# A two-layer encoder on one core: first loads, cross attention's output and the ends of the dense mixer reordered

## The edit

Five places are altered.

- First loads: the identity, x in two halves of columns and the first gain go first on the sync queue, and the weights wait for the first half of x. The other constants follow the first weight unit; the bias table goes on ScalarE's queue. In layer 0, TensorE transposes the first half, multiplies one piece, then transposes the second half. The bias products stand behind PB's first piece.
- Cross attention: the second half of the weighted values is made after one piece of XO's first block, where it was made after two. The high copy of the next input's first half waits for XO's second piece only.
- Dense first block: the eight pieces go by row halves (gate, gate, up, up; then again), and the loads with them. ScalarE's order of work here is as before.
- Last down-projection: it goes by halves of output columns. It waits for the low part of the hidden values only ahead of its second pass.
- Into layer 1: after the first column half is added to x, its gain and transposes are done ahead of the last piece of the down-projection.

```diff
         def dense_pe(pe, turn_rest, turn_next):
-            def piece(p, jobs, half=None):
+            def piece(p, jobs, half=None, hidden=None):
...
+                if hidden is not None:
+                    for t in range(NT):
+                        pe.wait_ge(high_copied, at("hi", hidden, "hid", t))
                 for hi, lo, c, b, st, en in jobs:
                     wh = whi[:, p % PIECE_SLOTS, 512 * c:512 * c + 512]
                     pe.matmul(bank[b][:, :], hi, wh, start=st, stop=False)
...
+                if hidden is not None:
+                    for t in range(NT):
+                        pe.wait_ge(dve_freed[t], at("lo", hidden, "hid", t))
...
+            def gate_up_first(g, p):
+                for b0, reader in ((0, "act"), (2, "dve")):
+                    for t in range(NT):
+                        fill(pe, b0 + t, reader)
+                for n_, (b0, i) in enumerate(((0, 0), (0, 1), (2, 0), (2, 1), (0, 2), (0, 3), (2, 2), (2, 3))):
+                    if n_ == 2:
+                        turn_rest()
+                    columns(p + n_, b0, i, None if b0 else i // 2)
+                    if i == 3:
+                        same(g, "GU"[b0 // 2])
...
-            def down(g, p, last):
-                for t in range(NT):
-                    pe.wait_ge(dve_freed[t], at("lo", g, "hid", t))
+            def down(g, p):
                 for i in range(4):
...
+            def down_last(g, p):
+                for c in range(2):
+                    for n_ in range(2):
+                        if c and n_:
+                            turn_next()
+                        piece(p + 2 * c + n_, [(hidT_hi[:, t, 2 * n_ + k], hidT_lo[:, t, 2 * n_ + k], k, 4 + 2 * t + c, False, n_ == 1 and k == 1)
+                                               for k in range(2) for t in range(NT)], None, None if c or n_ else g)
+                    same("dense", "out", c)
...
+        def dense_out(dve, c):
+            dve.wait_ge(piece_used, at("dense", "out", c))
+            cs = slice(512 * c, 512 * c + 512)
             for t in range(NT):
-                for c in range(2):
...
         def _(sp):
-            sp.dma_start(onehot_sb[:, :], onehot)
-            sp.dma_start(table_sb[:, :], a["rel_bias"])
-            sp.dma_start(x[:, :, :], a["x"].rearrange("b (t p) d -> p (b t) d", p=P))
-            sp.dma_start(cst[:, :], consts)
+            sp.dma_start(ident, consts[:, C_IDENT:C_IDENT + P])
+            sp.dma_start(x[:, :, 0:512], x_in[:, :, 0:512])
+            sp.dma_start(gain[0][:, :], a["norm_mix"][0].partition_broadcast(P))
+            sp.dma_start(x[:, :, 512:1024], x_in[:, :, 512:1024])
+            sp.wait_ge(x_loaded[0], at("x_in", 0))
...
+                    if n == 1:
+                        sp.dma_start(cst[:, C_IDENT + P:], consts[:, C_IDENT + P:])
...
-            dense_gu(0, U0)
+            dense_gu(0, U0, halves=(0, 0, 1, 1), sides=(0, 1, 0, 1))
...
         def _(act):
+            act.dma_start(onehot_sb[:, :], onehot)
+            act.dma_start(table_sb[:, :], a["rel_bias"])
...
-                sp_.through(l, "PA", 0)
-                to_high(l, "T1", hT_hi)
-                norm_sums(l, "mix", x, merged)
+                sp_.upto(l, "PA", 0, -1)
+                to_high(l, "T1", hT_hi, (0,))
+                sp_.upto(l, "PA", 0, 0)
+                to_high(l, "T1", hT_hi, (1,))
                 if l == 0:
                     act.wait_ge(bias_stored, at("bias_stored"))
                     act.dma_start(bias_rows[:, :, :], ...)
+                sp_.through(l, "PA", 0)
...
+                norm_sums(l, "mix", x, merged)
...
+                act.wait_ge(piece_used, at("used", blocks[(l, "XO", 1)].piece0 + 1))
+                to_high(l, "T3", hT_hi, (0,))
                 act.wait_ge(piece_used, at("lin", l, "XO", 1, 1))
-                to_high(l, "T3", hT_hi, (0,))
...
         def _(pe):
-                turn_all(l, "T1", h, norm_ready, lambda q, t: (l, "mix", "h", q, t))
-                linear(l, "PA", 0, hT_hi, hT_lo, "T1")
+                if l == 0:
+                    turn_all(l, "T1", h, norm_ready, lambda q, t: (l, "mix", "h", q, t), (0,))
+                linear(l, "PA", 0, hT_hi, hT_lo, "T1", last=1)
+                turn_all(l, "T1", h, norm_ready, lambda q, t: (l, "mix", "h", q, t), (1,))
+                linear(l, "PA", 0, hT_hi, hT_lo, "T1", first=1)
                 linear(l, "PA", 1, hT_hi, hT_lo)
+                linear(l, "PB", 0, hT_hi, hT_lo, last=1)
                 if l == 0:
+                    pe.wait_ge(consts_loaded, at("consts"))
                     pe.wait_ge(bias_loaded, at("bias_rows"))
...
-                linear(l, "PB", 0, hT_hi, hT_lo, last=1)
...
-                linear(l, "XO", 0, hT_hi, hT_lo, "X", "pv", last=2)
+                linear(l, "XO", 0, hT_hi, hT_lo, "X", "pv", last=1)
                 weigh_x(0, 1)
                 weigh_x(1, 1)
-                linear(l, "XO", 0, hT_hi, hT_lo, "X", "pv", first=2)
+                linear(l, "XO", 0, hT_hi, hT_lo, "X", "pv", first=1)
...
         def _(dve):
                 if l == 0:
-                    dve.wait_ge(x_loaded, at("x_in"))
-                dve.wait_ge(gain_loaded[0], at(l, "mix", "gain"))
-                for q in range(2):
+                    dve.wait_ge(first_gain_loaded, at(l, "mix", "gain"))
+                    for q in range(2):
+                        dve.wait_ge(x_loaded[q], at("x_in", q))
+                        for t in range(NT):
+                            times_gain(l, "mix", q, t)
+                sp_.upto(l, "PA", 0, -1)
+                to_low(l, "T1", hT_hi, hT_lo, (0,))
+                if l:
+                    dense_out(dve, 1)
                     for t in range(NT):
-                        times_gain(l, "mix", q, t)
+                        times_gain(l, "mix", 1, t)
+                sp_.upto(l, "PA", 0, 0)
+                to_low(l, "T1", hT_hi, hT_lo, (1,))
...
+                to_low(l, "T3", hT_hi, hT_lo, (0,))
                 add_to_x(l, "XO", 1, 0)
-                to_low(l, "T3", hT_hi, hT_lo, (0,))
...
                     dense_dve(dve, sp_)
+                    dense_out(dve, 0)
+                    dve.wait_ge(gain_loaded[0], at(1, "mix", "gain"))
+                    for t in range(NT):
+                        times_gain(1, "mix", 0, t)
```

More of the change, by code:

```diff
@@ L418, in trunk @@
         vector_step = sem("vector_step")
-        x_loaded = sem("x_loaded")
-        x_settled = sem("x_settled")
+        x_loaded = [sem(f"x{q}_loaded") for q in range(2)]
+        ident_loaded = sem("ident_loaded")
+        first_gain_loaded = sem("first_gain_loaded")
         y_normed = sem("y_normed")
@@ L621, in half_sq, with dense_pe @@
             return stats[:, c:c + 1]
-        def dense_pe(pe, turn_rest):
+        def dense_pe(pe, turn_rest, turn_next):
             def turn_hidden(g, ready):
@@ L652, in piece, with columns, gate_up @@
                 ins.then_inc(piece_used, mark(piece_used, "used", p))
-            def columns(p, b0, i, first=None):
-                piece(p + i, [(hT_hi[:, 2 * i + c, t * P:(t + 1) * P], hT_lo[:, 2 * i + c, t * P:(t + 1) * P], c, b0 + t,
+            def columns(p, b0, i, half=None):
+                piece(p, [(hT_hi[:, 2 * i + c, t * P:(t + 1) * P], hT_lo[:, 2 * i + c, t * P:(t + 1) * P], c, b0 + t,
                                i == 0 and c == 0, i == 3 and c == 1) for c in range(2) for t in range(NT)],
-                      None if first is None else i // 2)
-            def gate_up(g, p, between=None):
+                      half)
+            def gate_up_first(g, p):
[8 more added lines that the diff above has]
+                        same(g, "GU"[b0 // 2])
+            def gate_up(g, p, between):
                 for b0, reader in ((0, "act"), (2, "dve")):
@@ L664, in gate_up @@
                     for i in range(4):
[L665 to L668, removed]
+                        columns(p + 2 * b0 + i, b0, i)
+                        if b0 and i == 1:
                             turn_hidden(g, between)
                     same(g, "GU"[b0 // 2])
-            def down(g, p, last):
-                for t in range(NT):
-                    pe.wait_ge(dve_freed[t], at("lo", g, "hid", t))
+            def down(g, p):
                 for i in range(4):
-                    piece(p + i, [(hidT_hi[:, t, i], hidT_lo[:, t, i], c, 4 + 2 * t + c, False, last and i == 3)
-                                  for c in range(2) for t in range(NT)])
-            gate_up("dense first", P0)
+                    piece(p + i, [(hidT_hi[:, t, i], hidT_lo[:, t, i], c, 4 + 2 * t + c, False, False)
+                                  for c in range(2) for t in range(NT)], None, None if i else g)
+            def down_last(g, p):
[6 more added lines that the diff above has]
+                    same("dense", "out", c)
+            gate_up_first("dense first", P0)
             pe.wait_ge(expert_step, at("dense", "zero"))
@@ L686, in dense_pe @@
```

(83 more changed lines are left out.)

## The computation

```python
for layer in range(2):
    h = rms_norm(x, norm_mix[layer])
    parts = split(h @ w_in[layer])              # columns PA, PB, PC and three gates
    merged = sum(sigmoid(gate[m]) * (mixer_m(parts) @ w_branch[layer, m]) for m in "ABC")
    x = x + merged @ w_out[layer]
    x = x + memory_cross_attention(rms_norm(x, norm_xa[layer]), rms_norm(mem, norm_mem[layer]),
                                   xa_wq[layer], xa_wkv[layer], xa_wo[layer])
    hf = rms_norm(x, norm_ffn[layer])
    if layer == 0:                               # dense, 3584 hidden columns
        g, u = split(hf @ w_gu)
        x = x + (silu(g) * u) @ w_down
    else:
        x = x + top2_of_8_experts(hf)            # the same form, for each of 8 experts
return rms_norm(x, final_norm)
```

## Baseline

| | |
|---|---|
| time, median of 3 runs | 2062.62 us (2062.03 to 2064.29) |
| profiled execution, its own time | 2064.47 us |
| profiled execution, span from first to last instruction | 2062.7 us |
| mean granted clock of TensorE | 0.986 |
| TensorE matmul, busy | 1968.2 us (95%) |
| TensorE weight load, busy | 1618.3 us (78%) |
| VectorE, busy | 1553.6 us (75%) |
| ScalarE, busy | 1291.3 us (63%) |
| GpSimd, busy | 110.0 us (5%) |
| chain that ended last | TensorE 88%, VectorE 4%, ScalarE 3%, DMA 2% |

### Its profile

One profiled execution on the slowest core, in us unless ns is written; L12 is line 12 of the kernel. 1 busy time (PEld: TensorE's weight loads), 2 busy tenths in 40 slices (PEclk: granted clock), 3 DMA queues, 4 the chain that ended last, 5 costly groups with the idle time before them and its releaser, 6 DMA issues.

```text
span 2062.7 us, 28183 instructions
## 1 busy us (share of the span) xinstructions
PE 1968.2 (95%) x9434; PEld 1618.3 (78%) x9434; DVE 1553.6 (75%) x1753; ACT 1291.3 (63%) x1663; POOL 110.0 (5%) x98
## 2 busy tenths in 40 slices
PE   6998999999998988999889999999999999999998
PEld 5876778788887876778768888888888888888886
DVE  4776675554555776675579899898989989899897
ACT  3545654444443544654368787887778878778785
POOL 1131100000000131100000000000000000000000
PEclk9999999999999999999989999999999999999999
DMA  8342554455553342454359999999999999999994
GB/s 269 122 173 83 184 195 142 140 205 182 200 178 129 112 164 102 166 192 156 120 203 373 342 360 366 331 363 331 367 356 346 369 328 365 352 355 367 328 371 161
DMA packets 227907, 513.04 MB, mean 249 GB/s; under 512 B 8208, under 2 KB 19280, under 8 KB 227840
## 3 DMA queue, kind: packets, MB, share of 16 engines
q1 hardware_dynamic: 223584, 502.51, 68.2%
q0 software_dynamic: 2160, 7.52, 1.2%
q10 hardware_dynamic: 2096, 2.12, 0.3%
HBM read 511.05 MB, written 1.07 MB: 248 GB/s over the span
## 4 chain that ended last, share of the span: by engine, by line
PE 88%; DVE 4%; ACT 3%; issue 2%; DMA 2%; POOL 0%; SPq 0%; DVEq 0%; ACTq 0%; POOLq 0%
PE bank L824 15%; PE bank L830 15%; PE bank L825 15%; PE bank L1604 7%; PE bank L1610 7%; PE bank L1618 7%; PE bank L641 4%; PE bank L651 4%; PE bank L647 4%; PE bank L1631 2%; DVE wlo L470 2%; PE bank L776 2%; PE bank L792 2%; ACT whi L467 1%; PE bank L1653 1%
## 5 line engine op out<-in xcount | busy, mean ns | idle before, releaser
L470 DVE TENSOR_TENSOR wlo<-raw,whi 128x1024 fp32r<-128x1024 f32 (+3 forms) x958 | 1152.5, 1238 | 249.1 <-ACT whi L467 227.8
L467 ACT ACTIVATE whi<-raw 128x1024 fp32r<-128x1024 f32 (+3 forms) x958 | 995.5, 1056 | 292.8 <-PE bank L830 148.6
L824 PE MATMUL bank<-whi,xg_hi 128*128 128x512 f32 x896 | 354.5, 396 | 1.8 <-ACT whi L467 1.8
L825 PE MATMUL bank<-whi,xg_lo 128*128 128x512 f32 x896 | 349.2, 390 | 0.0
L830 PE MATMUL bank<-wlo,xg_hi 128*128 128x512 f32 x896 | 276.5, 390 | 0.0
L830 PEld LDWEIGHTS bank<-wlo,xg_hi 128*128 128x128 f32 x896 | 168.1, 188 | 36.3 <-DVE wlo L470 0.5
L824 PEld LDWEIGHTS bank<-whi,xg_hi 128*128 128x128 f32 x896 | 168.3, 188 | 36.0 <-ACT whi L467 2.6
L825 PEld LDWEIGHTS bank<-whi,xg_lo 128*128 128x128 f32 x896 | 168.4, 188 | 33.3
L1604 PE MATMUL bank<-whi,hT_hi 128*128 128x512 f32 (+3 forms) x576 | 154.4, 392 | 26.8 <-DVE merged L2081 16.8
L824 PE MATMUL bank<-whi,hidT_hi 128*128 128x512 f32 x448 | 175.1, 391 | 0.0
L825 PE MATMUL bank<-whi,hidT_lo 128*128 128x512 f32 x448 | 174.4, 389 | 0.0
(11 more groups left out here) (309 smaller groups left out, 2137.1 us busy)
## 6 DMA issues: line engine op xcount, KB each, us to landing
raw<-in_moe_w_gu SPq DMA_DIRECT2D x224, 1024.0 KB, 5.6
raw<-in_moe_w_down SPq DMA_DIRECT2D x112, 1024.0 KB, 5.6
raw<-in_w_in SPq DMA_DIRECT2D x34, 1024.0 KB, 4.9
raw<-in_ffn_w_gu SPq DMA_DIRECT2D x28, 1024.0 KB, 5.0
raw<-in_xa_wkv SPq DMA_DIRECT2D x16, 1024.0 KB, 5.1
raw<-in_ffn_w_down SPq DMA_DIRECT2D x14, 1024.0 KB, 4.8
raw<-in_w_branch SPq DMA_DIRECT2D x12, 1024.0 KB, 4.9
raw<-in_w_out SPq DMA_DIRECT2D x8, 1024.0 KB, 5.0
```

What stands on the lines that cost most here:

```text
L467: self.eng.activation(whi[:, ps, 0:size], src, ACT.Copy).then_inc(high_ready, mark(high_ready, "high", p))
L470: self.eng.tensor_tensor(wlo[:, ps, 0:size], src, whi[:, ps, 0:size].bitcast(F32), ALU.subtract).then_inc(low_ready, mark(low_ready, "low" ...
L824: pe.matmul(o, hi[:, k], wh, start=first and (c == 0 or outs[0] != outs[1]), stop=False)
L825: pe.matmul(o, lo[:, k], wh, start=False, stop=False)
```

## Expected

TensorE was taken to bound the kernel, busy for 95% of the span. The terms 2 + 5.8 - 2.5 + 0.9 + 9.7 summed to 16 us saved, so 2046.6 us, range 2041.5 to 2052.

## On the chip

Run time stayed within half a per cent, down by 0.34%.

The changed kernel takes 2056.53 us (median of 9 runs, 2055.18 to 2059.11), the kernel before 2063.51 us beside it (9 runs, 2062.03 to 2064.85): 7.0 us less, a ratio of 0.9966 with a 95% interval of 0.9956 to 0.9976. That is 9.9 us above the forecast. The profiled execution of the changed kernel took 2055.37 us with a span of 2053.6 us; TensorE is busy for 1968.6 us of it, as long as before.

A forecast was written before the change was run, and what follows sets the result against it.

The forecast's parts named there:

- Dense end: Last down-projection into the next layer: hidT_lo wait shrinks by 0.9 us, and column halves hide 9.7 us of 14.1 us.
- Cross attention: Both layers: the 1.63 us wait for split weights gets covered, 3.3 us; the hT_hi wait goes, 2.5 us.
- Dense mixer's first product: Wait of 1.27 us for hT_hi goes, as its copy no longer waits for XO's end; 2.5 us with layer 1's like.
- Silu ahead of the seventh piece: First dense block: TensorE waits for the seventh piece's split, which ScalarE does after silu; a loss of 2.5 us.
- Start: Layer 0: first products some 6 us earlier, mostly turned into a wait for bias_rows; 2 us gained by PB's first piece.
- the case that I feared: Start: bias_rows gets its share only once the weight queue pauses, landing at 60 us; then 2066 us; slower given 0.02.

## Afterwards

### Why the direction was right and the gain forecast twice too large

**Main cause of the outcome.** The kernel became 7.0 us faster (2063.51 to 2056.53 us) because TensorE no longer stands still, and no longer runs slow, between the dense mixer's last down-projection and layer 1's first products. With that end alone put back the kernel took 2065.62 us: 9.1 us slower, and no faster than the kernel before. The two traces show 10.5 us for this stretch, 0.8 us of it ahead of the last down-projection. Of the other 9.7 us, 5.7 us were waits (3.52, 0.27 and 1.88 us). The remaining 4.0 us were work at a low clock between them: the 16 transposes took 3.63 us, now 1.6 us, and layer 1's first piece 4.7 us without its wait, now 2.7 us, at a granted clock of 0.57 and 0.51 in most of it, now 1.00. What cross attention and the router gained besides, 5.3 us in the two profiled executions, was used up there: 3.6 us by two waits in the dense mixer's first block (one of them in place of a shorter one), 0.5 us by the start, whose early products ended in a wait for bias_rows, and 2.3 us by a slower clock in the mixers. Cross attention was not put back alone, so its part is read from the traces and not shown by a run.

**Dense end: right.** The forecast was 9.7 us from the end of the down-projection to the second piece of the next layer, and 0.9 us from a shorter wait for the low part of the hidden values. The trace has 9.7 us and 0.8 us: the column halves let VectorE add and scale one half while TensorE multiplies for the other. I took the stretch as a whole from the kernel before, so the 4.0 us of slow work were in the forecast without being named.

**Cross attention: right.** The two waits of 1.63 us for split weights were to go, 3.3 us; the traces show 1.9 us in each layer, 3.8 us. In layer 1 the wait of 1.27 us for the high copy ahead of the router went too, as forecast.

**Dense mixer's first product: wrong.** I let the wait of 1.27 us for the high copy go in layer 0 as well. The copy did come earlier, but the new order claims gate's and up's banks together at the block's start. Banks 2 and 3 still hold cross attention's output, which VectorE is adding to x (rows of gain and addition alternate, so the second addition ends 2.0 us after the first begins): the wait is now 2.29 us. The step missed is that a bank claimed earlier is waited for earlier: a gain of 1.27 us became a loss of 1.0 us, 2.3 us of the sum. The change's text names the fills, so this could have been read from the diff.

**Silu ahead of the seventh piece: right.** In the first block gate's last piece now comes sixth, and I expected TensorE to lose 2.5 us as the seventh piece's split stands behind silu on ScalarE; the wait was 2.30 us. With the first block's order alone put back, this wait and the one at the block's first product vanished and the trace was 4.9 us ahead from there on; the kernel took 2048.66 us, 7.9 us less than the changed kernel.

**Start: the mechanism was right, its size wrong.** I expected that bias_rows would still be issued about 19 to 20 us and land near 40 to 41 us, and that most of the 6 us of earlier start would turn into a wait: it was issued at 20.26 us, landed at 40.6 us, and TensorE waited for 3.74 us. But I left 2 us of gain, and the trace has a loss of 0.5 us. The term that failed is the price of the bias products: I left them at the 7.13 us of the kernel before, and they took 9.62 us, because the granted clock fell to 0.50 (1.2 GHz, where 1.00 is 2.4 GHz) while TensorE stood still and rose only in the course of the products. The Trainium skill, page "TensorE: Matmul & The Clock Gate", section "What's actually happening", says that the chip sets this clock by how busy TensorE has been, and gives 1.2 GHz for an idle one; the trace agrees, with 0.50 from 39 to 45 us. So this wait cost more than its length: 3.74 us of wait and 2.5 us of slow products, 6.2 us. The size varies: in two other profiled executions with the same start the products took 9.65 and 8.80 us, and what follows them came 0.7 us later and 0.7 us earlier than in the kernel before, so the start is worth nothing within 0.7 us. With bias_rows issued at 11.75 us instead, there was no wait, the products took 6.87 us at a clock of 1.00, and the kernel took 2049.38 us, 7.1 us less; 5.0 us of that is in the start. With the whole start put back it took 2052.89 us, with an interval that overlaps the changed kernel's: the early loads won nothing by themselves.

The load of bias_rows took about as long as in the kernel before, 20.3 against 21.4 us, and shared the DMA engines with the weights: from 20 to 41 us its queue moved 2.10 MB and the weights' queue 5.54 MB, about 100 of 365 GB/s. The Trainium skill, page "DMA: Bandwidth & Descriptors", section "Queues, rings and completion order", says that a DMA engine takes turns between the queues that have work, packet by packet; from 25 to 35 us the trace agrees, with 1413 of the profile's packets on the one queue and 1411 on the other, while from 20 to 25 us bias_rows had only 115 of 1053. So the case that I feared, bias_rows getting its share only once the weights' queue pauses and landing at 60 us, did not come. Only the time of issue was tried, and it hung on the load's place in ScalarE's order, behind the copy of the second transposed half.

**Mixers: not in the sum.** Between the start and cross attention the profiled execution lost another 1.1 us in layer 0 and 1.3 us in layer 1, where the order of TensorE's work is unchanged. It is the clock again: in layer 1 it was 0.90 from 715 to 730 us, against 1.00 in the same work of the kernel before (722 to 737 us); the rows of layer 0 are in the last section.

**The sum.** The forecast of 16 us, less 2.5 us for the start, 2.3 us for the banks and 2.3 us for the mixers' clock, is 8.9 us; the two profiled executions differ by 9.1 us. The medians differ by 7.0 us, as the profiled execution of the changed kernel lies below its median (2055.37 us) and that of the kernel before above (2064.47 us). Why one execution meets a slower clock than another was not settled. My range reached 5.4 us above the forecast; the start and the banks together took 4.8 us, and the mixers' clock, which I had put at nothing, 2.3 us more.

### What to carry to other kernels

Before an early start is counted as a gain, look for the next load that the started work will need: if that load is issued no earlier than before, the early start becomes a wait, and the load is what has to be moved. When an order of work is changed, go through every buffer that the new order claims sooner and every engine whose own order was left as it was. Price a wait on TensorE, new or removed, with the slow products that may follow it: here 3.74 us of wait were followed by 2.5 us of them, and the waits of 5.7 us that went took 4.0 us of them along.

### What the runs showed that I had not expected

The same gap can be followed by products at either clock. In layer 0 TensorE waits for the split weights of a piece in every kernel, for 2.44 us in the kernel before, 2.46 us in the changed one and 2.45 us in the one with bias_rows early. TensorE in the changed kernel, timeline from that wait on:

```profile
98.90 1.22 PE L1654 MATMUL bank<-wlo,hT_hi 128*128 128x512 f32 x4 [2.46 <-DVE wlo L471]
99.96 1.54 PE L1667 MATMUL bank<-cst,smA 128*128 128x128 f32 x8
102.41 2.07 PE L1640 MATMUL bank<-whi,hT_hi 128*128 128x512 f32 x4 [0.91 <-ACT whi L468]
104.28 1.91 PE L1646 MATMUL bank<-whi,hT_lo 128*128 128x512 f32 x4
```

and in the kernel with bias_rows early:

```profile
93.91 1.19 PE L1652 MATMUL bank<-wlo,hT_hi 128*128 128x512 f32 x4 [2.45 <-DVE wlo L471]
94.94 1.03 PE L1665 MATMUL bank<-cst,smA 128*128 128x128 f32 x8
97.42 1.19 PE L1638 MATMUL bank<-whi,hT_hi 128*128 128x512 f32 x4 [1.44 <-ACT whi L468]
98.44 1.08 PE L1644 MATMUL bank<-whi,hT_lo 128*128 128x512 f32 x4
```

From the first row to the group behind the fourth (at 105.99 and at 99.36 us) it is 7.1 us in the one and 5.5 us in the other, though the wait inside is the shorter one in the former; the mean granted clock from 95 to 110 us was 0.77 and 1.00 (0.89 in the kernel before). The wait for banks at the dense mixer's first product shows the same: after 2.29 us in the changed kernel the clock stayed at 1.00 and the first pass took 1.17 us; after 2.32 us in the one with the start put back it fell to 0.50 and the pass took 2.04 us. Nothing in these rows tells which of the two a wait will bring. A part of what two profiles differ by is therefore not shown to be the change's; the runs of one kernel here spread by 3 to 6 us.
